# Keys and last convolution rows stored from VectorE block transposes, and pointwise products one pair ahead

**Trace summary.** The page is one execution under the profiler, slowest core; times in us unless marked ns, Lnnn a source line. Parts: engine busy times, 40 slices in busy tenths (PEclk is TensorE's granted clock), DMA queues, the critical chain, the costliest instruction groups (busy, mean ns, idle before and its releaser), DMA issues.

```text
span 1336.7 us, 41877 instructions
## 1 busy us (share of the span) xinstructions
PE 1254.9 (94%) x16760; PEld 733.5 (55%) x16761; DVE 611.2 (46%) x1152; ACT 206.7 (15%) x386; POOL 139.8 (10%) x461
## 2 busy tenths in 40 slices
PE   8999999999997979789999999999999999999994
PEld 6777676577645545345555555555555445555552
DVE  0269995363235424234434443344334334434436
ACT  1111112343001111111111111111111111111111
POOL 2920000000001101000110011001110001010110
PEclk9999999999996999999999999999999999999997
DMA  9233335531879999999999999999999999999995
GB/s 312 101 113 119 125 126 180 169 129 70 321 296 379 429 428 429 428 429 429 428 429 429 428 429 428 429 430 427 430 426 421 429 430 428 429 427 429 430 427 188
DMA packets 57173, 459.71 MB, mean 344 GB/s; under 512 B 5426, under 2 KB 9250, under 8 KB 32539
## 3 DMA queue, kind: packets, MB, share of 16 engines
q1 hardware_dynamic: 56858, 459.03, 83.2%
q10 hardware_dynamic: 289, 0.33, 0.1%
HBM read 455.14 MB, written 4.73 MB: 344 GB/s over the span
## 4 chain that ended last, share of the span: by engine, by line
PE 84%; DMA 10%; issue 2%; DVE 2%; ACT 1%; ACTq 0%; DVEq 0%
PE PS L1382 27%; PE PS L1440 14%; PE PS L1089 13%; DMA SB<-in_w_down_dram 9%; PE PS L1370 6%; PE PS L1397 5%; PE PS L1276 3%; PE PS L1155 2%; PE PS L1287 2%; PE PS L1200 2%; PE PS L1399 2%; PE PS L1108 1%; PE PS L1115 1%; PE PS L1070 1%; PE PS L1431 1%
## 5 line engine op out<-in xcount | busy, mean ns | idle before, releaser
L1382 PE MATMUL PS<-SB 128*32 128x256 f32 x7424 | 429.2, 383 | 41.5 <-issue 26.6
L1382 PEld LDWEIGHTS PS<-SB 128*32 128x32 f32 x7424 | 243.2, 110 | 212.9 <-issue 65.7
L1440 PE MATMUL PS<-SB 128*32 128x256 f32 x3712 | 214.4, 382 | 8.0 <-DMA SB<-in_w_down_dram 7.8
L978 DVE SCALAR_TENSOR_TENSOR SB<-PS,SB 128x1024 f32<-128x1024 f32 x176 | 193.7, 1101 | 7.3 <-PE PS L1397 3.1
L989 DVE TENSOR_SCALAR PS<-PS 128x256 f32<-128x256 f32 x58 | 25.1, 433 | 357.9 <-PE PS L1387 357.9
L1089 PE MATMUL PS<-SB 128*128 128x320 f32 x640 | 172.7, 432 | 0.0
L1440 PEld LDWEIGHTS PS<-SB 128*32 128x32 f32 x3712 | 115.1, 110 | 89.5 <-DVE SB L1004 10.2
L1089 PEld LDWEIGHTS PS<-SB 128*128 128x128 f32 x640 | 121.4, 190 | 50.4
L720 DVE SCALAR_TENSOR_TENSOR SB<-SB 128x350 f32<-128x350 f32 x240 | 118.6, 576 | 0.0
L659 ACT COPY SB<-PS 128x256 f32<-128x256 f32 x58 | 21.6, 372 | 600.8 <-PE PS L1440 600.8
L1370 PE MATMUL PS<-SB 128*32 128x256 f32 (+1 forms) x1416 | 97.9, 390 | 0.0
(11 more groups left out here) (234 smaller groups left out, 915.2 us busy)
## 6 DMA issues: line engine op xcount, KB each, us to landing
SB<-in_w_gate_dram SPq DMA_DIRECT2D x64, 2048.0 KB, 17.8
SB<-in_w_up_dram SPq DMA_DIRECT2D x64, 2048.0 KB, 23.2
SB<-in_w_down_dram SPq DMA_DIRECT2D x64, 2048.0 KB, 26.1
SB<-in_w_in_dram SPq DMA_DIRECT2D x13, 2048.0 KB, 8.0
SB<-in_w_pw_dram SPq DMA_DIRECT2D x2, 2048.0 KB, 10.9
SB<-in_w_att_o_dram SPq DMA_DIRECT2D x2, 2048.0 KB, 7.7
SB<-in_w_out_dram SPq DMA_DIRECT2D x2, 2048.0 KB, 10.6
SB<-in_w_in_dram SPq DMA_DIRECT2D x4, 512.0 KB, 9.6
```

The lines of the kernel that those rows point to most:

```text
L978: dve.scalar_tensor_tensor(y, ps, gcol[:, tt:tt + 1], y, ALU.mult, ALU.add).then_inc(sem("yadd"), 1)
L1382: ins = pe.matmul(PS[32 * q:32 * q + 32, bank, 0:256], xg[:, c, :], buf[:, c, 256 * q:256 * q + 256], start=(c == 0), stop=False)
L1440: ins = pe.matmul(PS[32 * n:32 * n + 32, 2, 256:512], hT[:, ck, :], WD[par][:, ck, 256 * n:256 * n + 256], start=(ck == 0), stop=(ck == KC ...
```

**Starting point.**

| what | value |
|---|---|
| median of 3 runs | 1341.04 us (1334.97 to 1341.58) |
| the profiled execution's own time | 1338.52 us |
| its span in the profile | 1336.7 us |
| TensorE busy | 1254.9 us (94%) |
| VectorE busy | 611.2 us (46%) |
| ScalarE busy | 206.7 us (15%) |
| chain that ended last | PE 84%, DMA 10%, issue 2%, DVE 2%, ACT 1% |
| DMA traffic | 459.71 MB, mean 344 GB/s |

**Reference program.**

```python
q, k, v, u, ga, gb = split_in_proj(x, w_in, b_in)     # u = ua * sigmoid(ub)
o = band_attention(q, k_ext, v_ext, q_pos, k_pos, rel_bias)
y_att = o @ w_att_o
y_conv = silu(layer_norm(depthwise_conv(u_ext, w_dw) + b_dw)) @ w_pw
mix = sigmoid(ga) * y_att + sigmoid(gb) * y_conv
x = LayerNorm(alpha * x + mix @ w_out + b_out)
x = LayerNorm(alpha * x + moe(x))                     # top 4 of 32 experts, SwiGLU
# further outputs: k and v of the 256 prompt and 64 sample tokens (token major),
# and the last 30 rows of u of each group (token major)
```

**Change tried.** The last 30 convolution rows and the keys no longer pass through TensorE, PSUM and ScalarE. VectorE's block transpose (32x32 blocks) turns them in SBUF, and 8 and 64 stores with runs of 32 elements (128 bytes) write them: 8 for the convolution rows behind the centring, 32 for the keys after pair 3 and 32 after pair 7. In SyncE's order the stores of the first four key chunks stand between the two loads of attention output weights, and those of the last four between the second of these loads and the first expert's weights. In the attention loop the pointwise product of pair j+1 is issued beside the transposes of pair j, and ScalarE calls Exp once on a single column ahead of the loop.

```diff
-        ktok = view(5 * WB + 5120, 3, D)
+        kturn = view(5 * WB + 5120, KC, T)
-        convout = view(S0, 2, D, rows=HALO)
+        convturn = [view(S0 + D + i * 256, KC, 32) for i in range(2)]
...
-            sp.wait_ge(sem("convout_ready"), 4)
-            sp.dma_start(new_conv_p[0, 0], convout[:, 0, :]).then_inc(sem("conv_out"), 16)
-            sp.dma_start(new_conv_s[0, 0], convout[:, 1, :]).then_inc(sem("conv_out"), 16)
+            for k, dst in enumerate((new_conv_p[0, 0], new_conv_s[0, 0])):
+                sp.wait_ge(sem("conv_turned"), k + 1)
+                for g in range(4):
+                    sp.dma_start(dst.rearrange("t (c g n) -> t c g n", c=KC, g=4)[:, :, g, :],
+                                 convturn[k][32 * g + 32 - HALO:32 * g + 32]).then_inc(sem("conv_out"), 16)
...
-            sp.wait_ge(sem("ktok_ready"), 6)
-            sp.dma_start(nkp_v, ktok[:, 0:2, :]).then_inc(sem("k_out"), 16)
-            sp.dma_start(nks_v[PAST - NS_:PAST], ktok[0:NS_, 2, :]).then_inc(sem("k_out"), 16)
-            for s in range(2):
-                group(s, w_att_v[:, :, s, :], "pw_mm", 4 * (s + 1))
+
+            def keys_out(half):
+
+                ch = slice(4 * half, 4 * half + 4)
+                dst = new_k_p[0, 0].rearrange("t h d -> t (h d)").rearrange("(u p) (c g n) -> p c g u n", p=32, c=KC, g=4)
+                end = nks_v[PAST - NS_:PAST].rearrange("(u p) (c g n) -> p c g u n", p=32, c=KC, g=4)
+                sp.wait_ge(sem("k_turned"), 4 * half + 4)
+                for g in range(4):
+                    r = slice(32 * g, 32 * g + 32)
+                    for k in range(4 * half, 4 * half + 4):
+                        sp.dma_start(dst[:, k, g], kturn[r, k, 0:NP_].rearrange("p (u n) -> p u n", n=32)).then_inc(sem("k_out"), 16)
+                        sp.dma_start(end[:, k, g], kturn[r, k, NP_:T].rearrange("p (u n) -> p u n", n=32)).then_inc(sem("k_out"), 16)
+
+            group(0, w_att_v[:, :, 0, :], "pw_mm", 4)
+            keys_out(0)
+            group(1, w_att_v[:, :, 1, :], "pw_mm", 8)
+            keys_out(1)
...
-            sp.wait_ge(sem("k_out"), 32)
+            sp.wait_ge(sem("k_out"), 16 * 64)
...
-            for b in range(6):
-                tt, half = b // 2, b % 2
-                r = TT[tt][1]
-                act.wait_ge(sem("ktok_mm"), b + 1)
-                act.copy(ktok[0:r, tt, half * 512:half * 512 + 512], PS[0:r, KTOK_BANK[b], :]).then_inc(sem("ktok_ready"), 1)
-
+            act.activation(rsum[:, 11:12], eps_c, ACT.Exp)
             exps(0)
...
+            for k, col in enumerate((HALO + NP_ - 32, US + NS_ - 32)):
+                dve.transpose(convturn[k], uext[:, :, col:col + 32]).then_inc(sem("conv_turned"), 1)
...
                 dve.tensor_tensor(mixT[:, j, :], PS[:, 6 + j % 2, 0:T], gb[:, j, :], ALU.mult).then_inc(sem("pw_evac"), 1)
+                dve.wait_ge(sem("conv_turned"), 2)
+                dve.transpose(kturn[:, j, :], kT[:, j, :]).then_inc(sem("k_turned"), 1)
...
-            for b in range(4):
-                col = (HALO + NP_ - HALO) if b < 2 else (US + NS_ - HALO)
-                for c in range(4):
-                    ins = tr(PS[0:HALO, 4 + b, P * c:P * c + P], uext[:, 4 * (b % 2) + c, col:col + HALO])
-                ins.then_inc(sem("convout_mm"), 1)
...
-            for b in range(6):
-                tt, half = b // 2, b % 2
-                t0, r = TT[tt]
-                if b >= 4:
-                    pe.wait_ge(sem("ktok_ready"), b - 3)
-                for c in range(4):
-                    ins = tr(PS[0:r, KTOK_BANK[b], P * c:P * c + P], kT[:, 4 * half + c, t0:t0 + r])
-                ins.then_inc(sem("ktok_mm"), 1)
             pe.wait_ge(sem("z_ready"), KC)
             pe.wait_ge(sem("cv_in"), 16)
+            pointwise(0, 0)
+            pointwise(0, 1)
             for j in range(PAIRS):
-                pointwise(j, 0)
-                if j + 1 < PAIRS:
+                last = j == PAIRS - 1
+                if not last:
                     scores(j + 1)
                 if j >= 1:
                     attend(j - 1)
-                if j < PAIRS - 1:
-                    pointwise(j, 1)
-                    transpose_probs(j)
-                else:
-                    transpose_probs(j)
-                    pointwise(j, 1)
+                if not last:
+                    pointwise(j + 1, 0)
+                transpose_probs(j)
+                if j < PAIRS - 2:
+                    pointwise(j + 1, 1)
+            pointwise(PAIRS - 1, 1)
             attend(PAIRS - 1)
```

More of the change, by code:

```diff
@@ L33 @@
 MAXB = T // SLOTS
-KTOK_BANK = [3, 4, 5, 7, 3, 4]
 STAY = [0, 9, 2, 7, 4, 1, 3, 5, 6]
@@ L396, in _ @@
             sp.wait_ge(sem("kv_out"), 32)
-            sp.wait_ge(sem("conv_out"), 32)
+            sp.wait_ge(sem("conv_out"), 16 * 8)
         @block.gpsimd
@@ L596, in evac_p @@
                 if j == 0:
-                    act.wait_ge(sem("conv_out"), 32)
+                    act.wait_ge(sem("conv_out"), 16 * 8)
+                    act.wait_ge(sem("xr_ready"), 3)
                 act.copy(pt[:, 0:512], PS[:, 3, :])
@@ L1146, in _ @@
             pe.wait_ge(sem("y_summed"), 1)
-            pe.wait_ge(sem("convout_ready"), 4)
             pe.matmul(PS[:, 4, 0:CONVN], mean_w, y_sum, start=True, stop=True).then_inc(sem("mean_mm"), 1)
@@ L1209, in transpose_probs @@
                     pe.wait_ge(sem("pT_ready"), j)
-                else:
-                    pe.wait_ge(sem("ktok_ready"), 6)
                 for h in range(2):
```

**After the run.** Change in run time: +0.65%.

| | before | after |
|---|---|---|
| median, 9 runs each | 1340.87 us (1334.97 to 1343.83) | 1346.93 us (1345.71 to 1350.15) |
| ratio | 1 | 1.0065, 95% interval 1.0051 to 1.0078 |
| profiled execution's own time | 1338.52 us | 1346.34 us |
| its span | 1336.7 us | 1344.6 us |
| TensorE busy | 1254.9 us | 1251.0 us |

The account below looks back on a forecast made before the run. TensorE was taken to bound the kernel up to the output projection, expert weights afterwards. 4.8 us saved there is not cashed; 14 us of queue less 9 given back makes w_out about 5 us late: 1346 us, between 1334 and 1359.

Parts of the forecast that it names:

- Time on TensorE saved: Before the output projection: 16 convolution transposes (1.91 us) and 24 key transposes (2.9 us) go, attention output product 4.8 us earlier.
- has hardly a hole to fill: Attention loop: TensorE is busy throughout; issuing the pointwise product ahead fills only the loop's start.
- VectorE's turns: VectorE's block transposes: short against its free time; in the attention loop it works 18 of 38 us.
- Queue held 11 to 19 us, 14 likely: SyncE's queue: the last 32 key stores, at least 0.33 us per issue, hold up expert weights, norm parameters and w_out.
- 9 us given back: Load of w_out: 4 us from the earlier start and some 5 us hidden behind the attention weights' transfer offset the 14.
- Carried to the end: Expert stage: the experts come later together with the output projection, by about 5 us.
- saved but not cashed: Up to the output projection: 4.8 us of TensorE work saved brings no gain, as w_out is late by about 5 us.

**Why the prediction was right.**

The forecast, 1346 us, said that work is saved on TensorE, but that the new stores make `w_out`, the weights of the output projection, late, so that the kernel loses some 5 us. It took 1346.9 us by the median, 6.1 more than before. The path was right; several sizes on it were not.

**Main cause.** The kernel got slower because 32 small stores stand in SyncE's queue ahead of the loads that the end of the mixing stage waits for. Their issue takes 16.8 us (0.43 and 0.45 us each at the median, some more and 0.05 us between them, from 325.5 to 342.3 us); the first expert's weights and then `w_out` are issued late, and TensorE, though early, waits 10.87 us for `w_out` and then works at half clock for some microseconds. With these stores alone moved behind `w_out`, the kernel took 1337.0 us, 0.9991 of the old kernel's time (0.9980 to 1.0001), where the change as made took 1.0065 (1.0051 to 1.0078): the whole loss went. With the 32 issues left in place and a thirty-second of the bytes it took 1.0097, so no mass of bytes or short runs is needed to hold the queue. With all the runs in 2 issues it took 1.0022. Over these kernels the loss follows the time for which the stores hold the queue ahead of the loads, whatever holds it: no hold gave 0.9991, 8.3 us gave 1.0022, 16.8 us gave 1.0065 and 21.1 us gave 1.0097. The first 32 key stores held the queue just as long (292.0 to 308.0 us) and cost nothing that the chain shows: the next load in line could not be issued before 324.5 us, since its buffer was still in use.

**Time on TensorE saved: right in kind, half in size.** The prediction put the attention output product 4.8 us earlier; it was 2.5. The transposes of the convolution rows gave about 1.0 by the first scores (257.25 instead of 258.21 us), not 1.9: the profiled execution after was already 0.4 us later at the second projection, the gap between the copies of the cached keys and the next product grew from 0.1 to 0.4 us, and that product took 69.18 us instead of 68.92. The attention loop, which lost the key transposes, gave 1.6 instead of 2.9. The forecast said that the loop "has hardly a hole to fill"; the new order makes one. The trace after, from TensorE's groups between 318 and 320 us (busy us, mean ns, then the idle time before and what ended it):

```profile
L1229 PE MATMUL PS<-SB 128*64 128x128 f32 x4 | 0.4, 298 | 1.6 <-ACT SB L608 1.6
```

Before the last pair TensorE has issued what it can ahead, and the attention product needs the copies of the transposed probabilities; these stand on ScalarE behind the exponentials of the last pair. It waits 1.6 us with half a pointwise product still undone, which is about what the loop fell short by.

**VectorE's turns: right.** Eight turns of 128x320 take 0.50 us each, and the two for the convolution rows 0.40 and 0.44; none shows on the chain as a wait of TensorE.

**Queue held 11 to 19 us, 14 likely: right, a little low.** It was 16.8 us for the last 32 key stores. The forecast took the bounds from 0.33 us for any issue and 0.59 for one of 1024 short runs; the stores lay between, at 0.43 and 0.45. These alone make 14.0 us; the time between issues and a few longer issues make the rest.

**9 us given back: somewhat high.** Two returns were forecast, 4 us because the stores start earlier and some 5 us hidden behind the transfer of the attention weights. The stores began 2.0 us before the old kernel issued the first expert's weights (325.5 against 327.5 us), since less was saved on TensorE. And of the 14.8 us by which these weights were then issued later, 9.1 arrived at `w_out`, which landed at 372.3 instead of 363.3 us, so that 5.7 were returned. 16.8 less 7.7 made `w_out` 9.1 us late, where 14 less 9 had made 5. That the projection began only 7.4 us late comes from the 1.7 us that the load had to spare in the old kernel; the forecast named them, as under 2 us, but did not take them off.

**Left out: the clock.** While TensorE waited, its granted clock fell from 1.00 to 0.50, and the first matmuls after the wait ran at that level. That is 2.1 us on the projection (29.84 against 27.70 us), and it ended 9.5 us late. In the kernel whose stores were moved behind `w_out` the gap was 1.2 us, the clock stayed at 1.00 and the projection took 27.70 us.

**Carried to the end: nearly.** The forecast had the experts late by as much as the projection, and did not say why. The rows do: the next expert weights are issued when the projection ends (at 399.9 us before, 409.4 after), and until then the DMA engines have run dry. The kernel before, then the kernel after (window, its length, busy us of PE, PEld, DVE, ACT, POOL, granted clock, DMA share, GB/s):

```profile
390.00:400.00 10.00, 10.00 (x41) 3.40 (x40) 7.12 (x11) 0.82 (x3) 0.00 (x0) 1.00 0.04 15
```

```profile
400.00:410.00 10.00, 10.00 (x45) 3.72 (x44) 7.44 (x10) 0.32 (x2) 0.00 (x0) 1.00 0.00 0
```

So these rows show no harm that the late first expert's weights did by themselves; what counted was `w_out` and with it the end of the projection. The expert stage passed on most of those 9.5 us: its first long wait for weights ends 7.2 us later (497.5 instead of 490.2 us), the last 7.8, the span 7.9.

**The total: nearer than its parts.** A loss of 6.1 us between the medians, or 7.9 between the profiled spans, stands beside a forecast of 5. But `w_out` came 9.1 us late where 5 was forecast; the load's 1.7 us to spare took some of that back, the clock added 2.1, and 1.6 were returned in the expert stage. That the total came within a few us of the forecast all the same is in part luck. The forecast gave a chance of 0.40 to a loss of over 0.5% and 0.48 to a time within 0.5%; by the ratio of 1.0065 the first came, by the two medians (0.45%) the second.

**What was left for a gain.** With everything of the change kept and the stores behind `w_out`, the projection ends 2.8 us before that of the old kernel (397.0 against 399.8 us), but the measured gain is 0.09%, with an interval that reaches past 1 (0.9980 to 1.0001). The forecast called the work "saved but not cashed" because `w_out` is late. That is borne out up to the projection: once `w_out` is in time, the saving reaches it. That it reaches the end is not shown.

The Trainium skill, page "DMA: Bandwidth & Descriptors", section "Issuing engines are not separate DMA queues", says that the sequencer time to initiate a DMA "is usually small relative to the DMA itself". The trace disagrees for stores this small: a store of 32 KB took 0.43 us to issue and 1.6 us from issue to landing, and from 333.0 to 342.3 us, with nothing but such stores in the queue, the DMA engines were 0.27 busy. With one partition for each store they were 0.01 busy over the last 13 us. The same page of the Trainium skill, section "Rules for kernel authors", advises to coalesce transfers under 64 KB; these were 32 KB and 8 KB, and the runs agree: merged into one of 512 KB and one of 128 KB they took 1.0022 of the old kernel's time instead of 1.0065.

**What to carry to other kernels.**

Before putting many small DMAs on a queue, look at what stands behind them in that queue's order and when it is wanted: here 32 issues, 16.8 us together, delayed a load that had under 2 us to spare, while 32 like them, ahead of a load that could not start yet, cost nothing that the chain shows. If the stores are wanted by nobody soon, put them behind the loads on the path; the same stores then cost nothing that the total showed. And work taken from a bounding engine is a gain only if the next thing it needs arrives earlier too.

**What the runs showed of the hardware.**

- The issue of a store was not cheaper for less data: 32 partitions took 0.43 us (32 KB) and 0.45 us (8 KB) at the median, one partition of the same pattern 0.64 (1 KB) and 0.59 us (0.25 KB).
- An issue can hold the engine for long when much has been queued just before it: a store of 1024 runs of 128 bytes took 7.67 us to issue behind one of 4096, and the issue of the 16 KB router bias row 12.15 us behind some 8 MB of weights and parameters issued in the 7 us before. The DMA engines were fully busy in both stretches (1.12 and 1.00). That a full queue is the reason fits this and was not tested.
- TensorE's granted clock fell to 0.50 while it had no work: with a wait of 10.9 us the projection began at that level and took 2.1 us more, and with a wait of 3.0 us (the kernel with the runs in 2 stores) it took 3.1 us more, at 0.52 over its first 7 us. A wait of 14.2 us (the kernel with one partition for each store) also cost 3.1 us (30.77 instead of 27.70), and a gap of 1.2 us nothing. So the cost did not grow with the wait, which I had not expected. The kernel with 2 stores, over its projection (window, its length, busy us of PE, PEld, DVE, ACT, POOL, granted clock, DMA share, GB/s):

```profile
364.00:371.00 7.00, 6.47 (x8) 2.73 (x9) 0.00 (x0) 0.00 (x0) 0.00 (x0) 0.52 1.05 413
371.00:390.00 19.00, 19.00 (x46) 8.37 (x45) 1.40 (x2) 0.00 (x0) 0.00 (x0) 1.00 0.91 388
```
